# Two thirds of the adaLN modulation summed on VectorE from channel-major weights, with a trunk ring of five places

## What was changed

The 4096 columns leave the trunk's chunks, of which 24 remain. They come as 32 blocks of 512 KB, each with 128 channels on partitions and all 1024 inputs along the row. VectorE multiplies each block with the conditioning and sums along the row, once for each of the two conditionings. For this TensorE spreads the conditioning over all partitions once. The trunk's ring has five places; the sixth holds the spread conditioning and two block buffers. SyncE issues chunks and blocks in one fixed order: after chunk c it issues `BLOCKS_LOADED[c]` blocks, and block b waits until block b - 2 has been used. VectorE uses 5 blocks ahead of the convolution, 13 inside the attention, 7 ahead of merge units 8 to 15 and 7 behind them. The router's shift sum on TensorE moves behind gate unit 23.

With the new numbers chunks 4 to 12 are the projections cu to om, 13 to 15 the convolution's gates and merge weights, 16 to 18 the attention's, 19 to 21 the mLSTM's, 22 and 23 `w_out`.

```diff
-RING = 6
+RING = 5
...
+MOD_CHUNKS = 4
+MOD_FIRST, MOD_BLOCKS, MOD_BUFS = 16, 32, 2
...
-MODS_AFTER = [0, 2, 2, 2, 2]
...
+C_PROJ = [MOD_CHUNKS + i for i in range(len(PROJ))]
+C_MERGE = C_PROJ[-1] + 1
 C_OUT = C_MERGE + 3 * len(BRANCHES)
 N_TRUNK = C_OUT + 2
+FIRST_ISSUED = [0, 4, 1, 5, 2, 3]
+BLOCKS_LOADED = {5: 2, 6: 2, 7: 2, 8: 1, 14: 3, 15: 3, 16: 4, 17: 6, 18: 5, 19: 4}
+BLOCKS_EARLY, BLOCKS_SCORED, BLOCKS_PROBS, BLOCKS_MERGE = 5, [2, 2, 2, 3], [1, 1, 1, 1], [7, 7]
...
+                    if b >= MOD_BUFS:
+                        sp.wait_ge(S["block_used"], b - MOD_BUFS + 1)
+                    sp.dma_start(mod_buf[b % MOD_BUFS], w_mod_t[b]).then_inc(block_in[b % MOD_BUFS], 16)
+            def load_chunk(c):
+                if c >= RING:
+                    sp.wait_ge(S["chunk_used"], c - RING + 1)
+                sp.dma_start(ring[:, slot_of(c), :], trunk_w[c]).then_inc(slot_in[slot_of(c)], 16)
             for c in FIRST_ISSUED:
-                sp.dma_start(ring[:, slot_of(c), :], trunk_w[c]).then_inc(chunk_in[slot_of(c)], 16)
+                load_chunk(c)
             sp.dma_start(wgate[:, :, :], w_gate).then_inc(S["gatew_in"], 16)
             sp.dma_start(bgate[:, :], b_gate).then_inc(S["mrow_in"], 16)
             sp.dma_start(minit[:, :], m_init).then_inc(S["mrow_in"], 16)
...
-                sp.dma_start(ring[:, slot_of(c), :], trunk_w[c]).then_inc(chunk_in[slot_of(c)], 16)
+            sp.wait_ge(S["cond_kept"], 4)
+            load_blocks(BLOCKS_LOADED[5])
+            for c in range(max(FIRST_ISSUED) + 1, N_TRUNK):
+                load_chunk(c)
+                if c == C_PROJ[3]:
+                    sp.dma_start(kctx[:, :, :], k_ctx_t).then_inc(S["ctx_in"], 16)
+                    sp.dma_start(vctx[:, :], v_ctx).then_inc(S["ctx_in"], 16)
+                if c == C_PROJ[4]:
+                    sp.dma_start(cinit[:, :, :, :], c_init_t).then_inc(S["cinit_in"], 16)
+                load_blocks(BLOCKS_LOADED.get(c, 0))
...
+                             ).then_inc(slot_in[slot], 16)
+            sp.wait_ge(S["block_used"], MOD_BLOCKS)
+            load_expert(0, 0, MOD_SLOT)
+            for j in range(RING):
+                if j == RING - 2:
                     sp.wait_ge(S["merge_read"], 3 * KD)
                     for ahead in range(AHEAD):
                         if ahead == AHEAD - 1:
                             sp.wait_ge(S["state_stored"], 48)
                         load_expert(1, 1, ahead)
                 sp.wait_ge(S["chunk_used"], N_TRUNK - RING + j + 1)
-                if j == PER_EXPERT - 1:
+                if j == RING - 1:
                     sp.dma_start(bgu, b_gu).then_inc(S["bgu_in"], 16)
...
-                func(mod_rows[g], mod_bank[g][:, :], ACT.Copy).then_inc(S["mod_kept"], 1)
+            def keep_cond(s):
+                act.wait_ge(S["cond_spread"], s + 1)
+                for half in range(2):
+                    func(cond_rows[:, s, half * 512:(half + 1) * 512], bank[2 + half][:, :], ACT.Copy
+                         ).then_inc(S["cond_kept"], 1)
             for part in range(MOD_CHUNKS):
                 act.wait_ge(S["chunk_used"], part + 1)
                 func(part_rows[part], part_bank(part), ACT.Copy).then_inc(S["mod_kept"], 1)
+                if part == 0:
+                    keep_cond(0)
+                    keep_cond(1)
...
+            blocks = itertools.count()
+            def mod_blocks(n):
+                for b in itertools.islice(blocks, n):
+                    dve.wait_ge(block_in[b % MOD_BUFS], 16 * (b // MOD_BUFS + 1))
+                    if b:
+                        dve.wait_ge(S["block_used"], b)
+                    w = mod_buf[b % MOD_BUFS]
+                    for s, product in ((0, unread), (1, w)):
+                        ins = dve.scalar_tensor_tensor(product, w, 1.0, cond_rows[:, s, :], ALU.mult, ALU.mult,
+                                                       accum_out=mod[:, MOD_FIRST + b, s:s + 1])
+                    ins.then_inc(S["block_used"], 1)
+            def mod_finish():
+                dve.wait_ge(S["block_used"], MOD_BLOCKS)
+                rest = mod[:, MOD_FIRST:, :]
+                dve.tensor_tensor(rest, rest, over(pcol("b_mod", MOD_FIRST, MOD_BLOCKS), 2), ALU.add
+                                  ).then_inc(S["mod_summed"], 1)
+                dve.wait_ge(S["mod_summed"], 1)
+                link(dve.scalar_tensor_tensor(gain[:, 1, :, :], mod[:, 32:40, :], 1.0,
+                                              over(pcol("norm2", 0, KD), 2), ALU.add, ALU.mult))
             def first_norm():
...
+            mod_blocks(BLOCKS_EARLY)
...
             for p in range(NH // 2):
                 att_probs(2 * p)
                 att_probs(2 * p + 1)
+                mod_blocks(BLOCKS_PROBS[p])
                 att_turned(2 * p)
                 att_turned(2 * p + 1)
                 if p < NH // 2 - 1:
                     att_scores(2 * p + 2)
                     att_scores(2 * p + 3)
+                mod_blocks(BLOCKS_SCORED[p])
                 att_out(p)
...
-            for u in range(8, 24):
+            mod_blocks(BLOCKS_MERGE[0])
+            for u in range(8, 16):
+                merge(u)
+            mod_blocks(BLOCKS_MERGE[1])
+            mod_finish()
+            for u in range(16, 24):
                 merge(u)
...
+            def cond_spread(s):
+                if s:
+                    pe.wait_ge(S["cond_kept"], 2)
+                for k in range(KD):
+                    ins = pe.matmul(bank[2 + k // 4][:, (k % 4) * P:(k % 4 + 1) * P],
+                                    cond[:, k, s:s + 1].to_broadcast([P, P]), ident[:, :], start=True, stop=True)
+                ins.then_inc(S["cond_spread"], 1)
...
-                    mod_sum(c)
             part_sum(0)
             pe.wait_ge(S["consts_made"], 1)
             part_turn(0)
+            cond_spread(0)
             part_product(0, 0)
+            cond_spread(1)
             part_sum(1)
             part_turn(1)
             part_product(0, 1)
+            pe.wait_ge(S["cond_kept"], 4)
             part_product(1, 0)
...
                     ins = pe.transpose(bank[4 + i // 2][:, at:at + L], hm[:, s, i, :], ident[:, :])
             ins.then_inc(S["hm_turned"], 1)
-            pe.wait_ge(S["router_in"], 32)
-            for s in range(2):
-                for k in range(KD):
-                    ins = pe.matmul(bank[6][0:1, s * NE:(s + 1) * NE], mod[:, 24 + k, s:s + 1], wrt[:, k, :],
-                                    start=k == 0, stop=k == KD - 1)
-            ins.then_inc(S["shift_summed"], 1)
             for u in range(14, 16):
                 gate_unit(u)
             for u in range(8, 16):
                 merge_unit(u)
             for u in range(16, 24):
                 gate_unit(u)
+            pe.wait_ge(S["router_in"], 32)
+            pe.wait_ge(S["mod_summed"], 1)
+            for s in range(2):
+                for k in range(KD):
+                    ins = pe.matmul(bank[6][0:1, s * NE:(s + 1) * NE], mod[:, 24 + k, s:s + 1], wrt[:, k, :],
+                                    start=k == 0, stop=k == KD - 1)
+            ins.then_inc(S["shift_summed"], 1)
             pe.wait_ge(S["ym_ready"], 1)
             for u in range(16, 24):
                 merge_unit(u)
```

More of the change, by code:

```diff
@@ L1 @@
+import itertools
 from contextlib import ExitStack
@@ L39 @@
 CHUNK = 4096
-RING = 6
+RING = 5
+MOD_SLOT = RING
+Z_AT = (MOD_SLOT + 1) * CHUNK
 EXPERT_RING = 9
@@ L46 @@
 FINAL_SLOT = ((NE - 2) * PER_EXPERT + 3) % EXPERT_RING
-MOD_GROUPS, MOD_CHUNKS = 3, 4
+MOD_CHUNKS = 4
+MOD_FIRST, MOD_BLOCKS, MOD_BUFS = 16, 32, 2
 PROJ = ["cu", "cg", "qa", "ka", "va", "qm", "km", "vm", "om"]
@@ L83, with hybrid_layer @@
 N_TAB = T_ALL + 1
-def hybrid_layer(nc, trunk_w, w_gu, w_down, x_t, params, w_gate, b_gate, m_init, k_ctx_t, v_ctx,
+def hybrid_layer(nc, trunk_w, w_mod_t, w_gu, w_down, x_t, params, w_gate, b_gate, m_init, k_ctx_t, v_ctx,
                  c_init_t, rpb, w_router, b_router, b_gu, b_down, final_g,
@@ L114, in hybrid_layer @@
         first_tab = sb("first_tab", [1, 1], I32)
-        zf = big[:, RING * CHUNK:RING * CHUNK + 4 * len(PROJ) * TOK]
+        zf = big[:, Z_AT:Z_AT + 4 * len(PROJ) * TOK]
         z = zf.rearrange("p (a b) -> p a b", b=TOK)
@@ L146, in carve_all @@
             return out
-        tail = carve_all(big[:, RING * CHUNK + 4 * len(PROJ) * TOK:EXPERT_RING * CHUNK],
+        tail = carve_all(big[:, Z_AT + 4 * len(PROJ) * TOK:EXPERT_RING * CHUNK],
                          [("cinit", [2, MH, P + 1]), ("abias", [NH, L]), ("selrow", [MH, P], MH)])
@@ L177, in hybrid_layer @@
         att = carve_all(work, [("p", [2, 3 * L]), ("pt", [2, 3 * L])])
-        mod_rows = [work[:, at:at + 512] for at in (2048, 1536, 2048)]
-        mod_bank, turn_bank = [None, bank[5], bank[4]], [None, bank[0], bank[5]]
+        mod_slot = big[:, MOD_SLOT * CHUNK:(MOD_SLOT + 1) * CHUNK]
```

(52 more changed lines are left out.)

## What the kernel has to compute

```python
ctx_cond, lat_cond = jax.nn.silu(c_ctx), jax.nn.silu(c)
sh1, sc1, g1, sh2, sc2, g2 = jnp.split(ctx_cond @ w_mod + b_mod, 6, axis=-1)   # lat_cond for the latent pass
h = _rmsnorm(x, norm1_g) * (1 + sc1) + sh1
mix = _mixer(h)      # input projections; attention, convolution and mLSTM branches; gated merge; w_out
x = x + g1 * mix
h = _rmsnorm(x, norm2_g) * (1 + sc2) + sh2
x = x + g2 * _moe(h)                 # top 4 of 32 experts
y = _rmsnorm(x, final_g)
```

## Baseline

| | |
|---|---|
| median of 3 runs | 1301.52 us (1301.33 to 1303.4) |
| span of the profiled execution | 1300.9 us |
| PE, DVE, ACT busy | 1114.2, 355.4, 233.9 us |
| chain that ended last | PE 53%, DMA 41%, DVE 3% |
| moved by DMA | 476.32 MB, mean 366 GB/s |
| DMA in slices of 32.5 us, from slice 13 on | 377, 429, 427, 427 GB/s, and so on to the end |

### One profiled run, no edit

One profiled execution on the slowest core, in us unless ns is written; L12 is line 12 of the kernel. 1 busy time (PEld: TensorE's weight loads), 2 busy tenths in 40 slices (PEclk: granted clock), 3 DMA queues, 4 the chain that ended last, 5 costly groups with the idle time before them and its releaser, 6 DMA issues.

```text
span 1300.9 us, 25707 instructions
## 1 busy us (share of the span) xinstructions
PE 1114.2 (86%) x10302; PEld 571.8 (44%) x10303; DVE 355.4 (27%) x1027; ACT 233.9 (18%) x497; POOL 6.3 (0%) x24
## 2 busy tenths in 40 slices
PE   6999999999999979977996888776796787879894
PEld 4777887888853423332332323222232232323231
DVE  2189224420342212221221222211121122212122
ACT  2231236311131101110110101100010011111112
POOL 1000000000000000000000000000000000000000
PEclk8999999999999989998998899988898799999998
DMA  9999331434759999999999999999999999999996
GB/s 395 423 380 383 140 130 65 150 129 140 323 206 377 429 427 427 428 429 428 428 429 429 429 429 428 428 428 429 429 429 428 428 429 428 428 430 429 428 427 269
DMA packets 35493, 476.32 MB, mean 366 GB/s; under 512 B 3901, under 2 KB 5309, under 8 KB 6623
## 3 DMA queue, kind: packets, MB, share of 16 engines
q1 hardware_dynamic: 34048, 474.45, 86.9%
q10 hardware_dynamic: 1406, 1.32, 0.4%
HBM read 473.65 MB, written 2.10 MB: 366 GB/s over the span
## 4 chain that ended last, share of the span: by engine, by line
PE 53%; DMA 41%; DVE 3%; ACT 1%; issue 1%; DVEq 0%; SPq 0%; ACTq 0%
DMA big<-in_w_down 31%; PE low L1185 14%; PE bank L1696 13%; DMA big<-in_w_gu 10%; PE bank L1730 7%; PE low L1413 3%; PE low L1199 2%; PE bank L1185 2%; PE bank L1658 2%; PE bank L1622 1%; ACT h L452 1%; PE bank L1216 1%; PE bank L1703 1%; DMA big<-in_trunk_w 1%; PE bank L1244 1%
## 5 line engine op out<-in xcount | busy, mean ns | idle before, releaser
L1696 PE MATMUL bank<-big,h 128*32 128x512 f32 x2816 | 370.2, 655 | 90.3 <-DMA big<-in_w_gu 87.6
L1696 PEld LDWEIGHTS bank<-big,h 128*32 128x32 f32 x2816 | 83.2, 114 | 317.8 <-issue 180.5
L1730 PE MATMUL bank<-big,h 128*32 128x256 f32 x2816 | 173.9, 396 | 53.0 <-DMA big<-in_w_down 43.8
L1185 PE MATMUL low<-h,big 128*128 128x256 f32 x832 | 184.6, 381 | 0.0
L1185 PEld LDWEIGHTS low<-h,big 128*128 128x128 f32 x832 | 156.5, 190 | 24.7 <-issue 3.2
L452 ACT ACTIVATE h<-h 128x256 f32<-128x256 f32 x44 | 18.3, 416 | 721.1 <-DVE h L1131 721.1
L1730 PEld LDWEIGHTS bank<-big,h 128*32 128x32 f32 x2816 | 89.0, 113 | 124.4 <-DMA big<-in_w_down 48.6
L452 ACT ACT_TABLE_LOAD x68 | 87.2, 1283 | 5.0 <-PE bank L1449 1.7
L1142 DVE TENSOR_TENSOR side<-bank,h 128x512 f32<-128x512 f32 x44 | 30.4, 692 | 201.4 <-PE bank L1730 201.4
L1046 DVE TENSOR_SCALAR side<-iota,work 128x32 f32 (+1 forms) x90 | 17.4, 238 | 219.9 <-issue 219.9
L1064 DVE TENSOR_TENSOR side<-bank,side 128x256 f32<-128x256 f32 x45 | 19.1, 425 | 148.0 <-PE bank L1622 148.0
(11 more groups left out here) (276 smaller groups left out, 718.4 us busy)
## 6 DMA issues: line engine op xcount, KB each, us to landing
big<-in_w_gu SPq DMA_DIRECT2D x128, 2048.0 KB, 27.4
big<-in_w_down SPq DMA_DIRECT2D x64, 2048.0 KB, 27.2
big<-in_trunk_w SPq DMA_DIRECT2D x32, 2048.0 KB, 12.3
x<-in_x_t SPq DMA_DIRECT2D x1, 1024.0 KB, 4.9
out_y_tok<-x SPq DMA_DIRECT2D x4, 256.0 KB, 2.5
big<-in_c_init_t SPq DMA_DIRECT2D x1, 516.0 KB, 30.1
big<-in_rpb SPq DMA_DIRECT2D x1, 512.0 KB, 32.2
out_c_new<-big ACTq DMA_DIRECT2D x1, 512.0 KB
```

What stands on the lines that cost most here:

```text
L1185: ins = pe.matmul(to, w[:, k, b * P:(b + 1) * P], src[:, k, :], start=k == 0, stop=k == KD - 1)
L1696: ins = pe.matmul(up_sum(q), mo["xg"][:, k % 2, k // 2, :], up_weights(expert_slot(e, j), i, q), start=False, stop=k == KD - 1, skip_group ...
L1730: ins = pe.matmul(bank[7][q * SLOTS:(q + 1) * SLOTS, 0:QW], mo["actt"][:, k % 2, k // 2, :], down_weights(expert_slot(e, GU_CHUNKS + j), i ...
```

## Forecast, written ahead of the run

The prediction took TensorE's leaving of the trunk to set the end, with DMA streaming the experts at full rate after it. Attention 10 + merge stage 14 + 11 - 1 (turns gone) = 34 us later: 1335 us, range 1317 to 1350.

## Measured

Run time went up by 4.1%.

The changed kernel takes 1354.8 us (median of 4 runs, 1354.5 to 1357.6) against 1301.4 us: ratio 1.0408, 95% interval 1.0396 to 1.0421. The forecast was 1335 us with a range to 1350. The direction was right, the size too small by 20 us.

A forecast was written before the change was run, and what follows sets the result against it.

The forecast's parts named there:

- the 14.3 us of TensorE's sums: Trunk: four pairs of chunks at 3.57 us leave TensorE; most cannot come through, as the softmax waits for VectorE's convolution.
- The gain of 2 to 3 us forecast at the first softmax: First softmax: the gate sums' earlier start, less the spreading of the conditioning, gains an estimated 2 to 3 us.
- The loss at the merge stage: Merge unit 8: seven blocks at 22 us against 8.3 us slack, 14 us lost; gate unit 16: about 11 us.
- The loss in the attention: Attention's last copy: block 17, issued behind chunk 17, which waits for the last late projection, makes it 9 to 10 us later.
- The way to a faster kernel that the prediction named: Blocks fill only VectorE's idle time, the 3 us ahead of the softmax stay: about 1298 us; chance of faster 0.06.

## Afterwards

### Why the prediction was right in kind and 20 us short

The main cause is the issue order. One engine issues the trunk's chunks and the modulation blocks in one fixed order and waits in that order, so a block waits behind a chunk that TensorE has yet to make room for, and a chunk behind blocks that VectorE has yet to use. With that order alone changed, and every pass of VectorE kept, the time fell from 1354.8 to 1322.7 us: 32 of the 53 us. The next part is VectorE's blocks where TensorE needs VectorE for other things: with the blocks spread over VectorE's idle stretches as well, the kernel took 1304.7 us, against 1302.7 us of the kernel before, measured beside it.

The Trainium skill says in "DMA: Bandwidth & Descriptors", section "Anatomy of one DMA — SWDGE (gpsimd) path", that a transfer's semaphore wait is held by the sequencer that issues it, before the transfer is dispatched. The section is on transfers that GpSimd issues; the changed kernel's trace shows the same for SyncE: it stood 220.7 us at blocks, once for 93.1 us, and chunk 18 behind that one had a free place from about 227 us (chunk 13 was used up then) but was issued only after block 20, at 299 us. The sum of such waits is not the cost: with the order alone changed SyncE still stood 164.2 us at blocks.

Point by point:

- That the 14.3 us of TensorE's sums, removed, would hardly come through, because the convolution on VectorE holds the first softmax: right. With about 12 us of those sums left out of the kernel before, its merge stage ended 0.4 us earlier (337.52 against 337.92 us): 8.3 us went in the wait for the convolution, and most of the rest in slower matmuls behind it. The gain of 2 to 3 us forecast at the first softmax did not come; the softmax came 0.6 us later (129.02 against 128.39 us), since block 4 was issued behind a chunk and VectorE stood 6.7 us for it ahead of the convolution. With that block alone issued ahead of the chunk the kernel took 1351.2 us, 3.6 us less, and the first softmax came at 125.07 us, 3.3 us earlier than before the change.
- The loss at the merge stage: right in place and size. Forecast 14 us for the weights of merge unit 8 and the blocks ahead of it, and 11 us for those of gate unit 16. In the trace the delay grew by 13.8 us over merge units 8 to 15 (from 22.5 to 36.3 us), and gate unit 16 waited 11.7 us. The 22 us that the seven blocks ahead of merge unit 8 were put at came out as 22.4 us.
- The loss in the attention: the step that failed, a mis-sized term. The prediction put the attention's last copy on VectorE 9 to 10 us later, because block 17 is issued behind a chunk that waits for the last late projection. The waits of the same kind in the three rounds before it took as small, enough only to use up the 2 to 3 us gained ahead of them. The copy came 20.7 us later (205.58 against 184.91 us). The round with block 17 took 9.4 us more, as forecast. But the three rounds before it took 21.5, 18.8 and 19.9 us in place of 16.5, 10.6 us more, because in each of them, too, a block stood behind a chunk: VectorE waited 9.3, 6.9 and 8.0 us there, and 5.3 us for block 17. With the blocks of the attention alone issued ahead of those chunks the kernel took 1341.4 us, 13.4 us less. This term makes some 11 of the 20 us by which the forecast was short.
- The clock: left out of the sum. Behind TensorE's new waits of 9.5 to 14.8 us the granted clock was 0.53 to 0.90, between the levels of 1.2 and 2.4 GHz in the mean of a stretch, and the same 16 matmuls took 5.48 us in place of 3.62 behind one of them. With the waits filled with matmuls of no use the clock behind them was 1.00 and the kernel took 1349.6 us: 5 us less, in part the same time as in the rounds above. The Trainium skill, "TensorE: Matmul & The Clock Gate", section "HAM oscillation — how this bites in real kernels", describes a kernel whose waits for DMA between bursts of matmuls put the clock back; the filled run agrees, and here waits for VectorE did the same.
- What the change adds as such costs little. The kernel before with a ring of five places and nothing else took 1303.7 us against 1302.7 us (ratio 1.0004, 0.9995 to 1.0014). The sixty-four passes of 1.22 us found room in VectorE's idle time: with the order changed and the blocks spread over it, the merge stage ended 2.4 us earlier than before the change.
- The way to a faster kernel that the prediction named, blocks in idle time only and some 3 us gained, about 1298 us, held for the trunk but not for the time. With the blocks spread so, the merge stage ended 2.4 us earlier than before, yet the kernel took 1304.7 us: its profile lost 1.6 us while the experts ran and 3.5 us in TensorE's last three steps. Only when two blocks of the late projections (7 us) were also put into TensorE's wait for the convolution did the time fall below that of before: 1298.8 us against 1302.7 us.

### What to carry to other kernels

Where one engine issues two streams of loads, write down for each load what its issue waits for and what stands behind it: a wait in the order holds back every later load, also those with a free place. Follow this through every round of a loop, not only the last. Work taken off an engine is worth only what the next wait leaves of it; here the wait ahead of the first softmax and the slower matmuls behind it took nearly all of it until other work was moved into that wait. And where a change makes TensorE wait, count the clock behind the wait.

### What the runs showed that was not expected

Executions of one kernel differ by up to 6 us, and the profiles, one of each kernel, show a place where some of this can come from: TensorE's last three steps. They took 4.1 us in the profile of before (granted clock 1.00 in them) and 7.6 us in that of the changed kernel and of the one with late projections ahead (0.50 in them). Ahead of them TensorE had waited 2.9 us for the last chunk in the first and 4.2 us in the other two. The length of the wait alone does not decide: in the kernel before with a ring of five places the steps took 6.4 us behind a wait of 2.6 us. Whether filling that wait helps is open. With it five of six executions lay between 1294.1 and 1296.7 us, and without it five of eight between 1298.7 and 1299.9 and three between 1294.2 and 1296.6; the wait in the filled profile was a short one in any case.

A change that alters the modulation's values alters the work: 49 and 45 expert passes in place of 44, so whole times of such kernels say nothing, and only the stages ahead of the experts can be compared.
